# Residual adds moved from VectorE to GpSimd in a one-layer decoder step on eight cores

## The diff under test

The add `h += z` of some tiles moves from VectorE's to GpSimd's program: column blocks 0 to 3 (of 8) of every WO tile and of the D2 tiles 1 and 2; all columns of the embedding, but for tile 0 of pass 0 (all on VectorE) and tile 2 of pass 1 (blocks 4 to 7 on VectorE, behind the four scalings). Waits on an add follow its engine. In GpSimd's program the adds stand between weight loads. The last embedding tile of pass 0 is addressed in two half-rows as that of pass 1 was.

```diff
+    def by_pool(p, st, ti, i):
+        return i < 2 and (st == WO or (st == D2 and ti >= 1))
+    def added(p, st, ti, i):
+        return (pool_h if by_pool(p, st, ti, i) else dve_post).done("h", p, st, ti, i)
+    def y_by_pool(p, ti, c):
+        return c < 4 if (p, ti) == (1, 2) else (p, ti) != (0, 0)
+    def y_done(p, ti, c):
+        return (pool_y if y_by_pool(p, ti, c) else dve_ple).done("y", p, ti, c)
...
@@ ScalarE: seven_products (post_weigh and pre_square likewise wait on added)
             if ffn == 1:
-                act.wait_ge(*dve_post.done("h", p, WO, 2, 3))
+                act.wait_ge(*added(p, WO, 2, 1))
+                act.wait_ge(*added(p, WO, 2, 3))
             elif p == 1:
-                act.wait_ge(*dve_ple.done("y", 0, 2, 7))
+                act.wait_ge(*y_done(0, 2, 7))
@@ VectorE: gate_up
+                    if (p, ffn, n) == (1, 0, 2):
+                        dve.wait_ge(*y_done(0, 1, 7))
@@ VectorE: post_step
-            if i:
+            if i and not by_pool(p, st, ti, i - 1):
                 h = res(P, c0, w)[:, 2 * i - 2:2 * i, :]
                 dve.wait_ge(*dve_post.done("t", p, st, ti, i - 1))
                 tt(h, post_z2(P, st, ti, i - 1), h, ALU.add).then_inc(*dve_post.up("h", p, st, ti, i - 1))
@@ VectorE: cast
-            dve.wait_ge(*dve_post.done("h", p, D2, ti, 3))
+            if ti >= 1:
+                dve.wait_ge(*added(p, D2, ti, 1))
+            dve.wait_ge(*added(p, D2, ti, 3))
@@ VectorE: final
-            for b in range(max(c - 1, 0), c + (c == 7)):
+            for b in range(max(c - 1, 0), c + (c == 7)) if ti == 0 and p == 0 else ():
                 h = fold2(P, ti, res(P, c0, w)[:, b, :])
                 dve.wait_ge(*dve_ple.done("zr", p, ti, b))
                 tt(h, ple_z(P, ti, b), h, ALU.add).then_inc(*dve_ple.up("y", p, ti, b))
@@ VectorE: last_final keeps the scaling; its add goes to last_added
-            tt(z, z, r).then_inc(*dve_ple.up("zr", p, ti, 2 * i + 1))
-            dve.wait_ge(*dve_ple.done("zr", p, ti, 2 * i + 1))
-            tt(h, z, h, ALU.add).then_inc(*dve_ple.up("y", p, ti, 2 * i + 1))
+            tt(last_z(P, i), last_z(P, i), r).then_inc(*dve_ple.up("zr", p, ti, 2 * i + 1))
+        def last_added(P, ti, i):
+            dve.wait_ge(*dve_ple.done("zr", P.idx, ti, 2 * i + 1))
+            tt(last_h(P, i), last_z(P, i), last_h(P, i), ALU.add).then_inc(*dve_ple.up("y", P.idx, ti, 2 * i + 1))
...
                 for i in range(4):
                     last_final(P, 2, i)
+                last_added(P, 2, 2)
+                last_added(P, 2, 3)
@@ GpSimd
+        def add_post(P, st, ti):
+            c0, w = P.out_tiles[st][ti]
+            for i in range(2):
+                h = res(P, c0, w)[:, 2 * i:2 * i + 2, :]
+                pool.wait_ge(*dve_post.done("t", P.idx, st, ti, i))
+                pool.tensor_tensor(out=h, in0=post_z2(P, st, ti, i), in1=h, op=ALU.add).then_inc(
+                    *pool_h.up("h", P.idx, st, ti, i))
+        def add_embedding(P, ti):
+            c0, w = P.ple_tiles[ti]
+            for c in range(8):
+                h = fold2(P, ti, res(P, c0, w)[:, c, :])
+                pool.wait_ge(*dve_ple.done("zr", P.idx, ti, c))
+                pool.tensor_tensor(out=h, in0=ple_z(P, ti, c), in1=h, op=ALU.add).then_inc(
+                    *pool_y.up("y", P.idx, ti, c))
+        def add_last(P, n):
+            for i in range(n):
+                pool.wait_ge(*dve_ple.done("zr", P.idx, 2, 2 * i + 1))
+                pool.tensor_tensor(out=last_h(P, i), in0=last_z(P, i), in1=last_h(P, i), op=ALU.add).then_inc(
+                    *pool_y.up("y", P.idx, 2, 2 * i + 1))
...
                 if (p, ffn) == (1, 0):
                     for i in range(3):
                         fill(g0 + i, F_DOWN[1] + i)
+                    add_post(PASSES[0], D2, 2)
                     pool.wait_ge(*xt_in[1][0].done(1))
                     fill(g0 + 3, F_DOWN[1] + 3)
+                    add_embedding(PASSES[0], 1)
+                    add_last(PASSES[0], 4)
...
                     fill(g0 + 3, f0 + F_V)
+                    for ti in range(3):
+                        add_post(P, WO, ti)
                     continue
...
+                add_post(P, D2, 1)
+        add_embedding(PASSES[1], 0)
+        add_post(PASSES[1], D2, 2)
+        add_embedding(PASSES[1], 1)
+        add_last(PASSES[1], 2)
@@ SyncE: store
-            sp.wait_ge(*dve_ple.done("y", P.idx, ti, k1 - 1))
+            sp.wait_ge(*y_done(P.idx, ti, k1 - 1))
```

More of the change, by code:

```diff
@@ L191, in build_program @@
     pool_set = tally("pool_set")
+    pool_h = tally("pool_h")
+    pool_y = tally("pool_y")
     pe_xstat = tally("pe_xstat")
@@ L360, in ple_sg, with last_z, last_h @@
         return sg_t[:].rearrange("p a s -> p (a s)")[:, w * i:w * i + w]
+    def by_pool(p, st, ti, i):
[6 more added lines that the diff above has]
+        return (pool_y if y_by_pool(p, ti, c) else dve_ple).done("y", p, ti, c)
+    def last_z(P, i):
+        c0, w = P.ple_tiles[2]
+        if P.idx == 0:
+            z = z_t[:].rearrange("p k s -> p (k s)")[:, 768 * i + 768:768 * i + 1536]
+            return z.rearrange("p (c a s) -> p c a s", c=2, a=2)
+        z = bigf[:, 0:NFF * 576].rearrange("p (j s) -> p j s", j=NFF)[:, 6 + 4 * i:10 + 4 * i, c0 // 2:(c0 + w) // 2]
+        return z.rearrange("p (c a) s -> p c a s", c=2)
+    def last_h(P, i):
+        return res(P, *P.ple_tiles[2])[:, 2 * i:2 * i + 2, :].rearrange("p c (a s) -> p c a s", a=2)
     CX, CY, CZ = 0, 2, 6
@@ L927, in post_weigh @@
             elif st == WO and ti == 2:
-                act.wait_ge(*dve_post.done("h", p, st, 0, c // 2))
+                act.wait_ge(*added(p, st, 0, c // 2))
             elif st != WO and ti >= 1:
-                act.wait_ge(*dve_post.done("h", p, st, ti - 1, c // 2))
+                act.wait_ge(*added(p, st, ti - 1, c // 2))
             elif st != WO and c == 0:
@@ L953, in pre_square @@
             p, (c0, w) = P.idx, P.out_tiles[st][ti]
-            act.wait_ge(*dve_post.done("h", p, st, ti, i))
+            act.wait_ge(*added(p, st, ti, i))
             act.activation(out=pre_sq(P, st, ti, i), in_=res(P, c0, w)[:, 2 * i:2 * i + 2, :],
@@ L1557, in product @@
             if (p, ti) == (0, 1) and c >= 6:
-                dve.wait_ge(*dve_post.done("h", p, D2, 2, 3))
+                dve.wait_ge(*added(p, D2, 2, 1))
+                dve.wait_ge(*added(p, D2, 2, 3))
             tt(ple_z(P, ti, c), fold2(P, ti, bank_of("emb", p, ti, c)[:, 0:w]),
@@ L1574, in last_final @@
         def last_final(P, ti, i):
-            p, (c0, w) = P.idx, P.ple_tiles[ti]
+            p, w = P.idx, P.ple_tiles[ti][1]
             if i == 0:
@@ L1579, in last_final @@
             dve.wait_ge(*act_ple.done("zg", p, ti, 2 * i + 1))
[L1580 to L1588, removed]
-            tt(z, z, r).then_inc(*dve_ple.up("zr", p, ti, 2 * i + 1))
-            dve.wait_ge(*dve_ple.done("zr", p, ti, 2 * i + 1))
-            tt(h, z, h, ALU.add).then_inc(*dve_ple.up("y", p, ti, 2 * i + 1))
+            r = r_t[:, 0, 0:w].rearrange("p (a s) -> p a s", a=2).unsqueeze(1).broadcast_to([128, 2, 2, w // 2])
+            tt(last_z(P, i), last_z(P, i), r).then_inc(*dve_ple.up("zr", p, ti, 2 * i + 1))
+        def last_added(P, ti, i):
+            dve.wait_ge(*dve_ple.done("zr", P.idx, ti, 2 * i + 1))
+            tt(last_h(P, i), last_z(P, i), last_h(P, i), ALU.add).then_inc(*dve_ple.up("y", P.idx, ti, 2 * i + 1))
         def ple_with_post(P, ti):
@@ L1818, in sp_program @@
             if p == 0:
-                sp.wait_ge(*dve_ple.done("y", 0, 0, 7))
+                sp.wait_ge(*y_done(0, 0, 7))
                 sp.wait_ge(*pe_tok.done(0, D2, 2, 7))
```

## The computation

```python
h = x + 0.5 * rmsnorm(swiglu(rmsnorm(x, ffn1_pre_g), ...), ffn1_post_g)          # D1
...                                                                              # mixer
h = h + rmsnorm(y, mix_post_g)              # y = [group A | group B] @ w_out    # WO
h = h + 0.5 * rmsnorm(swiglu(rmsnorm(h, ffn2_pre_g), ...), ffn2_post_g)          # D2
gate = sigmoid(h @ ple_w_gate)
h = h + rmsnorm(gate * (p_emb @ ple_w_proj), ple_post_g)                         # embedding
```

## Baseline

| | |
|---|---|
| time, median of 3 runs | 1328.36 us (1327.7 to 1329.02) |
| profiled execution: its time, its span | 1328.61 us, 1327.3 us |
| spans of the eight cores | 1318.7 to 1327.3 us |
| granted TensorE clock, mean by core | 0.985 to 0.990 |
| TensorE busy | 1270.7 us (96%), 7974 matmuls |
| VectorE busy | 812.8 us (61%), 1434 instructions |
| ScalarE busy | 632.8 us (48%), 1305 instructions |
| GpSimd busy | 94.6 us (7%), 185 instructions |

### One profiled run, no edit

One profiled execution on the slowest core, in us unless ns is written; L12 is line 12 of the kernel. 1 busy time (PEld: TensorE's weight loads), 2 busy tenths in 40 slices (PEclk: granted clock), 3 DMA queues, 4 the chain that ended last, 5 costly groups with the idle time before them and its releaser, 6 DMA issues.

```text
span 1327.3 us, 24592 instructions; the slowest of 8 cores (1318.7 to 1327.3 us)
## 1 busy us (share of the span) xinstructions
PE 1270.7 (96%) x7974; PEld 765.5 (58%) x7974; DVE 812.8 (61%) x1434; ACT 632.8 (48%) x1305; POOL 94.6 (7%) x185
## 2 busy tenths in 40 slices
PE   8999999999999999999989899999999989999994
PEld 6577765654555777755544344448446434444773
DVE  3477833477848877713647877507767767760567
ACT  3355525344376455523358244335545734441555
POOL 2000010000000000020000000100100000001000
PEclk9999999998999999999999999999999989999997
DMA  9574454384200534482292745561932034459011
GB/s 205 103 120 73 89 93 83 46 146 74 41 1 1 96 65 85 77 137 40 44 258 112 184 86 96 91 116 29 166 70 41 1 64 83 78 95 159 18 64 64
DMA packets 30842, 115.88 MB, mean 87 GB/s; under 512 B 3840, under 2 KB 6144, under 8 KB 29440
## 3 DMA queue, kind: packets, MB, share of 16 engines
q0 software_dynamic: 25296, 90.25, 40.2%
q1 hardware_dynamic: 5424, 24.07, 5.2%
HBM read 195.04 MB, written 9.51 MB: 154 GB/s over the span
## 4 chain that ended last, share of the span: by engine, by line
PE 76%; DVE 9%; ACT 5%; issue 5%; DMA 4%; POOL 0%; DVEq 0%; ACTq 0%; SPq 0%; POOLq 0%
PE ps L498 34%; PE ps L591 23%; PE ps L672 7%; PE ps L759 3%; PE ps L460 3%; PE ps L467 3%; DMA ring<-w 3%; DVE nT L1225 2%; DVE big L1228 2%; DVE z L1228 2%; PE ps L709 1%; DMA h<-xT 1%; DVE big L1225 1%; PE ps L770 1%; PE ps L560 1%
## 5 line engine op out<-in xcount | busy, mean ns | idle before, releaser
L591 PE MATMUL ps<-big,ring 128*128 128x384 bf16 (+2 forms) x2112 | 329.0, 318 | 1.9 <-DMA ring<-w 1.9
L591 PEld LDWEIGHTS ps<-big,ring 128*128 128x128 bf16 x2112 | 206.9, 98 | 122.6 <-issue 4.5
L498 PE MATMUL ps<-ring 128*128 128x288 bf16 (+1 forms) x1528 | 257.9, 321 | 0.0
L498 PE MATMUL ps<-nT,ring 128*128 128x288 bf16 (+1 forms) x1384 | 228.7, 316 | 4.3 <-DVE big L1228 3.2
L876 ACT ACTIVATE z<-ps 128x288 f32<-128x288 f32 (+1 forms) x312 | 147.7, 475 | 153.5 <-PE ps L498 96.4
L498 PEld LDWEIGHTS ps<-ring 128*128 128x128 bf16 x1528 | 149.5, 98 | 91.4
L1228 DVE TENSOR_TENSOR z<-ps,z 128x288 f32<-128x288 f32 (+1 forms) x312 | 159.7, 534 | 50.5 <-PE ps L498 30.6
L498 PEld LDWEIGHTS ps<-nT,ring 128*128 128x128 bf16 x1384 | 135.1, 98 | 81.8 <-issue 9.3
L1715 POOL DMA_DIRECT2D ring<-w x170 | 90.3, 538 | 1119.9 <-PE ps L498 420.7
L1228 DVE TENSOR_TENSOR nT<-nT 128x768 bf16<-128x768 bf16 (+2 forms) x54 | 28.5, 534 | 186.2 <-ACT nT L919 175.6
L919 ACT ACTIVATE nT<-ps 128x384 bf16<-128x384 f32 (+2 forms) x96 | 45.3, 472 | 171.3 <-PE ps L591 169.3
(11 more groups left out here) (117 smaller groups left out, 1100.3 us busy)
## 6 DMA issues: line engine op xcount, KB each, us to landing
ring<-w POOLq DMA_DIRECT2D x170, 512.0 KB, 9.0
y<-h SPq DMA_DIRECT2D x3, 1536.0 KB, 13.5
big<-xT SPq DMA_DIRECT2D x2, 2048.0 KB, 12.7
h<-xT SPq DMA_DIRECT2D x2, 2048.0 KB, 10.1
h<-xT SPq DMA_DIRECT2D x2, 1536.0 KB, 13.8
y<-h SPq DMA_DIRECT2D x1, 2048.0 KB, 6.3
h<-xT SPq DMA_DIRECT2D x2, 768.0 KB, 8.6
big<-pT POOLq DMA_DIRECT2D x2, 512.0 KB, 15.7
```

Of the source, the lines that this page charges most:

```text
L498: ins = pe.matmul(out, weight[:, m, 128 * k:128 * k + 128], tokens[:, k0 + k, :], start=(start and k == 0), stop=(k == 3), skip_group_chec ...
L591: return pe.matmul(outs[c][:, 0:w], lhs, rhs, start=(k == 0), stop=(k == nk - 1), skip_group_check=True)
```

## Timing with the edit

Slower: a run takes 1.6% more time than it did.

The changed kernel took 1349.28 us (median of 4 runs, 1345.90 to 1351.09) against 1328.03 us for the kernel before beside it: a ratio of 1.0158, 95% interval 1.0145 to 1.0170. The change costs 21 us. All eight cores pay: their spans are 1339.9 to 1346.5 us, before 1318.7 to 1327.3 us.

The account below looks back on a forecast made before the run. TensorE, busy 1270.7 of 1327.3 us, was taken to bound the kernel, so adds count only where it, or the end, waits on VectorE. The four places' gains sum to 9.8 us; half kept, 5 us, gives 1323.4 us, range 1317 to 1336.

Parts of the forecast that it names:

- three places: TensorE's waits on VectorE: 6.4 us before the gate matmuls, 3.2 us before pass 1's seven products, 4.2 us before the second feed-forward.
- the tail: Four pairs of scaling and adding behind the last statistic, then the store; two adds run beside the scalings, worth 1.4 us.
- four terms: Gains at the gate product, seven products, second feed-forward and tail, from adds taken off VectorE; sum 9.8 us.
- the gate product: Gate matmuls needing the cast residual: two adds fewer ahead of each cast, gaining 3.2 us of a 6.4 us wait.
- the seven products: First seven-product matmuls of pass 1: four adds of 768 elements leave VectorE, more than the whole 3.2 us wait.
- the second feed-forward: Its first products: two adds per tile leave VectorE ahead of them, gaining 2 us of a 4.2 us wait.
- GpSimd's add takes 1.8 to 2.4 us at 768 elements: Estimate for moved adds, scaled by size from a 128-element GpSimd instruction of 0.29 to 0.40 us.
- Two adds, 4.2 us, just fit beside VectorE's remaining five instructions, 4.8 us: At a cast, GpSimd's two adds keep up beside VectorE's work, small delays eating part of the gain.
- The strongest way to a slower kernel: GpSimd's adds and VectorE's two-SBUF-operand instructions take turns; moved adds cost the chain about 10 us, 1338 us; chance a third.
- One chance in three: Chance given to GpSimd's adds and VectorE's two-SBUF-operand instructions taking turns; slower by over 0.2% got 0.33.

## Afterwards

### Why the prediction was wrong

The prediction was 1323.4 us, faster; the kernel took 1349.3 us, 1.58% slower than before. The main cause: GpSimd's add and a VectorE instruction with both tensor operands in SBUF take turns and hardly overlap, so a moved add is not taken off the chain but put back into it as a longer one. With VectorE's multiplier for two of the three tiles of the mixer's output product left in PSUM, and every moved add still on GpSimd, the loss fell from 1.58% to 0.95%, two adds of 768 elements in the second tile took 3.6 us instead of 7.6 us, and the stretch of these two tiles in pass 0 went from 34.8 us back to 27.5 us (27.3 us before the change). With GpSimd's adds cut to 16 elements, one still took 4.28 us beside VectorE's run and 0.22 us behind it.

- *VectorE's adds count only where TensorE waits on VectorE, at three places and in the tail; taking them away is worth 9.8 us.* The direction holds and the size was low: with GpSimd's adds all but empty the kernel took 1314.1 us, about 14.5 us less than before. Of the four terms three came: 2.9 us for the forecast 3.2 ahead of the gate product, 3.2 for 3.2 ahead of the seven products, 1.9 for 1.4 in the tail. The 2 us ahead of the second feed-forward did not come (4.2 us either way); 1.8 us ahead of a sum of squares of the embedding came in their place, uncounted, so that these places add up to 9.8 us again by luck. The rest the sum left out: TensorE's matmuls took 3.0 us less, and nearly 2 us are not traced.
- *GpSimd's add takes 1.8 to 2.4 us at 768 elements.* Undisturbed it took 1.7 to 1.8 us, just under that. The adder's own length is not the loss, since beside multiplications that read PSUM the same adds cost next to nothing.
- *Two adds, 4.2 us, just fit beside VectorE's remaining five instructions, 4.8 us.* This step failed. It added the two engines' work as if it ran in parallel. VectorE's instructions there are a value times the reciprocal root and a value plus the residual, each with both tensors in SBUF. Ahead of the first cast to bfloat16, three of these multiplications took 1.4 us each beside GpSimd's adds, where one took 0.95 us before. TensorE's wait for the casts, ahead of the gate product, went from 6.4 to 8.0 us, that ahead of pass 1's seven products from 3.2 to 4.8 us; the tail stayed at 5.7 to 5.8 us, so its 1.4 us did not come.
- *The strongest way to a slower kernel is that the two take turns, about 10 us, 1338 us, one chance in three.* The mechanism was this, the price half of what was measured. It priced each moved add by its extra length at the places where VectorE was already waited for. The mixer's output product was priced only by the wait ahead of the second feed-forward, yet with its adds put back the loss was 0.34% of the 1.58%, and with them alone on GpSimd it was 1.01%. There the moved blocks are the first two, whose squares ScalarE takes first; blocked to the end of VectorE's run, they come last. TensorE's wait for those squares went from 3.5 to 12.1 us. Behind these waits the granted clock fell to 0.53 for 5 us where it had been 1.00, and over the kernel the same matmuls took 6.4 us longer.
- *One chance in three* was too little for a way of losing that bore on nearly every instruction of the chain. The Trainium skill, "SBUF — State Buffer", section "Who interferes with whom", says that a VectorE instruction with two SBUF inputs contends with a GpSimd instruction that reads SBUF, and that one with at most one SBUF input, outside VectorE's two-port modes, does not. The traces agree on both: four multiplications took 6.8 us with both operands in SBUF and 3.55 us with one in PSUM, beside the same two adds.

What stays open: the part of the mixer's output product was traced to turn-taking by an edit in two of its three tiles. The third tile, which was left as changed, keeps some 6 us of the 8 us that this edit did not bring back; for it, for the casts and for the embedding the same cause is read from the timeline (eight multiplications of the embedding in 11.5 us beside eight adds, where one took 0.74 us) and was not tried. The two halves of the change add up to 1.35% of 1.58%.

### What to carry to other kernels

Before moving elementwise work from VectorE to GpSimd, list the operands of what VectorE runs at that moment. Here multiplications with one operand in PSUM left GpSimd free (four in 3.55 us instead of 6.8 us); beside a run of instructions with both operands in SBUF a moved add is a longer add on the same chain. If it must be moved, keep one operand of VectorE's neighbours in PSUM; giving GpSimd the blocks that are needed last may help too, but was not tried. Where a residual feeds the next norm's squares, delaying the first block delays all of them, and TensorE, which waited 12.1 us for them instead of 3.5 us, pays again at its lower clock (0.53 for 5 us behind such waits).

### What the runs showed of the hardware that was not expected

- Who wins is not simply who comes first. In the first tile of the mixer's output product in pass 0 the two engines alternated, instruction by instruction; in the second, an add of GpSimd waited for the VectorE instruction under way and for all four that followed (5.86 us, of which 1.7 us were its own; 4.28 us with 16 elements), though these four began after it. The three cores read (0, 5 and 6) agree tile by tile. The Trainium skill's "SBUF — State Buffer", section "SBUF: two separate sides", has the engine that starts first get the pair of SBUF ports that the two share for the whole instruction, while the other blocks; the second case shows a loser that loses several times in a row. What decides between the two patterns these runs do not show.
- The blocking is counted in busy time: a 16-element add shows 4.28 us inside VectorE's run and 0.22 us behind it. Busy time and mean of a group on GpSimd or VectorE therefore overstate the work; the shortest of the group is nearer to it.
- Bfloat16 token sums of 2048 elements are held up as well: 5.56 us for two beside GpSimd's adds, 2.35 us before.
